# A hybrid encoder layer on 8 cores: new order of the input projections, six PSUM banks for a tile's gates, square roots by Ln and Exp

### Which function is being tuned?

```python
# x: (8, 2048, 1024) float32; D_FF 2816, 8 heads of 64, chunks of 64 frames
def rmsnorm(x, g):
    return x * lax.rsqrt(jnp.mean(x * x, axis=-1, keepdims=True) + EPS) * g

def rg_lru_group(xr, gr, conv_w, conv_b, wa, ba, wx, bx, lam):
    xc = causal_dwconv(xr, conv_w, conv_b)                 # width 4
    r = sigmoid(blockdiag(xc, wa) + ba)
    i = sigmoid(blockdiag(xc, wx) + bx)
    log_a = RG_C * r * jax.nn.log_sigmoid(lam)
    a = jnp.exp(log_a)
    mult = jnp.sqrt(-jnp.expm1(2.0 * log_a))               # sqrt(1 - a^2)
    bterm = mult * (i * xc)
    h = scan(h_t = a_t * h_(t-1) + bterm_t)
    return h * jax.nn.gelu(gr)

def chunk_attention_group(q, k, v, rel_bias):
    # every chunk attends to itself and 8 chunks back; softmax(q k / 8 + bias[rel]) v
    ...

mod = jax.nn.silu(c) @ ada_w + ada_b
sh1, sc1, g1, sh2, sc2, g2 = jnp.split(mod, 6, axis=-1)
h = modulate(rmsnorm(x, norm1_g), sh1, sc1)
xr, gr, q, k, v = split(h @ w_in)
y = concatenate([rg_lru_group(xr, gr, ...), chunk_attention_group(q, k, v, rel_bias)])
x = x + g1 * (y @ w_out)
h = modulate(rmsnorm(x, norm2_g), sh2, sc2)
ug, uv = jnp.split(causal_dwconv(h @ w_up, ffn_conv_w, ffn_conv_b), 2)   # width 3
x = x + g2 * ((jax.nn.silu(ug) * uv) @ w_down)
return rmsnorm(x, final_g)
```

### Which lines change?

- Tile 0 is projected in the order XR, K, Q, V, without its GATE groups and gates. Its GATE groups and gates, its square roots and its scan stand in the list of tile 1, behind the norm of tile 1.
- A tile's four GATE groups and eight gate matmuls form one block that is not cut by attention. It uses six banks in turn (0 to 3, 6, 7); its first use of banks 0 to 3 waits for the Exp passes that read the last scores, and the next scores wait until the block's last users of these banks were read out. Tile 0's first items use six banks too.
- The square root of the decay is exp(0.5 ln(.)), two passes of ScalarE in one table set with Exp. All tables are loaded by hand-placed loads: one ahead of each block, one behind it, and one at each end of the up projection.
- The first tap of the recurrent convolution moves from ScalarE to VectorE. Half of the shifts behind the first norm move from ScalarE to GpSimd. Of tile 0's projections the XR groups too are now read by ScalarE and VectorE in turn.
- c has a semaphore of its own; the other small parameters are waited for later. GATE's weights are loaded behind the attention tables, x of tile 1 waits for V's weights, and each load of x2t is two.
- The pieces of the modulation vector are spread otherwise. The reciprocal of the softmax stays on VectorE.

```diff
--- before.py
+++ after.py
...
@@ -20,6 +20,7 @@
 XR, GATE, Q, K, V = range(5)
+TABLES = {6: "natural_log_exp_and_others", 11: "gelu_apprx_tanh_and_others", 18: "silu_and_others"}
 def att_steps():
@@ -38,38 +39,59 @@
 BATCHES = [[b for b in range(N_ATT // 2) if ATT[2 * b]["qt"] == qt] for qt in range(4)]
+def inp(p, mc, t):
+    return ("I", p, mc, t)
+def gates(t):
+    out = [("tab", 11)]
+    for f in range(4):
+        out += [inp(GATE, f, t), ("R", t, f, 0), ("R", t, f, 1)]
+    return out + [("tab", 6)]
+def first_items():
+    out = [("xc", 0)] + [inp(XR, f, 0) for f in range(4)] + [inp(K, 0, 0), ("cv", 0, 0), inp(K, 1, 0), ("cv", 0, 1)]
+    out += [inp(K, 2, 0), ("cv", 0, 2), inp(K, 3, 0), ("cv", 0, 3)] + [inp(Q, mc, 0) for mc in range(4)] + [inp(V, mc, 0) for mc in range(4)]
+    return out
+def norm_items(t):
+    return [("N", t)] + [("h", t, kc) for kc in range(8)]
 def tile_items(s):
...
+    out = []
     if s == 1:
...
+        out += [("sq", 1, kc) for kc in range(8)] + norm_items(1) + [gates(0)] + [("ga", 0, f) for f in range(4)] + [("sr", 0)]
+        out += [("xc", 1), inp(XR, 0, 1), ("sc", 0, 0), inp(XR, 1, 1), ("sc", 0, 1), inp(XR, 2, 1), ("sc", 0, 2), inp(XR, 3, 1), ("sc", 0, 3)]
+        out += [("yr", 0, f) for f in range(4)] + [("M", 4)]
+    else:
+        out += [("yr", s - 1, f) for f in range(4)]
+        out += [("xc", s)] + [inp(XR, f, s) for f in range(4)]
+        if s == 2:
+            out += [("M", 7)]
+    if s < 3:
         out += [("sq", s + 1, kc) for kc in range(8)]
+    for mc in range(4):
+        out += [inp(K, mc, s), ("cv", s, mc)]
+    if s == 1:
+        out += [("M", 5)]
+    if s == 3:
+        out += [("M", 9)]
+    out += [inp(Q, mc, s) for mc in range(4)]
     if s == 2:
...
+        out += [("M", 8)]
+    out += [gates(s)] + [("ga", s, f) for f in range(4)]
+    out += [inp(V, 0, s), ("sr", s)] + ([("N", s + 1)] if s < 3 else [])
+    nxt = [("h", s + 1, kc) for kc in range(8)] if s < 3 else []
+    for mc in range(1, 4):
+        out += [inp(V, mc, s), ("sc", s, mc - 1)] + nxt[2 * mc - 2:2 * mc]
+    out += [("sc", s, 3)] + nxt[6:]
+    if s == 1:
+        out += [("M", 6)]
+    if s == 3:
+        out += [("M", 10), ("M", 11)]
     return out
 def out_items():
...
@@ -100,16 +127,16 @@
         cum += share[n]
-        while at < len(items) and (done < total * cum / sum(share) or not WEIGHT.get(items[at][0], 0)):
-            done += WEIGHT.get(items[at][0], 0)
-            out.append(items[at])
+        while at < len(items) and (done < total * cum / sum(share) or not weigh(items[at])):
+            done += weigh(items[at])
+            out += items[at] if isinstance(items[at], list) else [items[at]]
             at += 1
     out += [("hs", 0, kc) for kc in range(8)] + [("M", 0), ("M", 1)] + [("ha", 0, kc) for kc in range(8)]
-    out += tile_items(0) + [("et",)]
+    out += [("tab", 0)] + first_items() + [("tab", 1), ("et",)]
     for s in (1, 2, 3):
@@ -130,10 +157,37 @@
 def by_act(e):
-    return e[0] in ("R", "N", "S") or (e[0] == "I" and (e[1] == GATE or (e[3] == 0 and e[1] != XR and e[2] % 2 == 1)))
+    return e[0] in ("R", "N", "S") or (e[0] == "I" and (e[1] == GATE or (e[3] == 0 and e[2] % 2 == 1)))
 BYA = [by_act(e) for e in RING]
 CNT = [sum(1 for m in range(n + 1) if BYA[m] == BYA[n]) for n in range(len(RING))]
+def banks():
+    bank, prev, front, after = [], [], [], {}
+    last, block, turn, nb = {}, False, 0, 0
+    used = set()
+    for i in SEQ + [("S", 3)]:
+        if i[0] == "tab":
+            block, turn = i[1] in (11, 0), 0
+        elif i[0] == "A":
+            after[i[1]] = sorted(used)
+            used = set()
+            nb += 1
+        elif i[0] in WEIGHT:
+            b = (0, 1, 2, 3, 6, 7)[turn % 6] if block else 6 + turn % 2
+            turn += 1
+            n = len(bank)
+            bank.append(b)
+            prev.append(last.get(b))
+            front.append(nb if b < 4 else 0)
+            last[b] = n
+            if b < 4:
+                used = {m for m in used if bank[m] != b} | {n}
+    return bank, prev, front, after
+BANK, PREV, FRONT, AFTER = banks()
 def build_program():
...
@@ -308,13 +363,18 @@
     def ring_bank(e):
-        return 6 + ENT[e] % 2
+        return BANK[ENT[e]]
+    def shifted(h, t):
+        h.wait_ge(h1, 4 * t + 4)
+        h.wait_ge(h1p, 4 * t + 4)
     def tile(t):
     def sp_program(h):
-        h.dma_start(out=p_c, in_=cT[:, :]).then_inc(prm_in, 16)
+        h.dma_start(out=p_c, in_=cT[:, :]).then_inc(c_in, 16)
         def load_x(t):
@@ -325,16 +385,20 @@
         for t in (1, 2, 3):
-            h.wait_ge(h1, 8 * t)
+            if t == 1:
+                h.wait_ge(win_in[V], 16)
+            shifted(h, t - 1)
             load_x(t)
         def load_x2t(t):
-            h.dma_start(out=x2t[t % 3][:], in_=x_v[:, :, t * 512:(t + 1) * 512]).then_inc(x2_in[t % 3], 16)
-        filled(h, ("I", GATE, 3, 3))
+            for i in range(2):
+                h.dma_start(out=x2t[t % 3][:, 4 * i:4 * i + 4, :], in_=x_v[:, 4 * i:4 * i + 4, t * 512:(t + 1) * 512]).then_inc(x2_in[t % 3][i], 16)
+        filled(h, ("I", V, 3, 3))
         load_x2t(0)
         h.wait_ge(yr, 16)
+        h.wait_ge(hl, 16)
         load_x2t(1)
@@ -374,10 +438,11 @@
         h.dma_start(out=wxbd[:], in_=wx_bd[:, :]).then_inc(wg_in, 16)
-        for p in (K, Q, V, GATE):
+        for p in (K, Q, V):
             h.dma_start(out=winb[p][:], in_=win_v[:, :, p * 512:(p + 1) * 512]).then_inc(win_in[p], 16)
         h.dma_start(out=Etab[:], in_=tbias.rearrange("h p n -> p h n")).then_inc(tab_in, 16)
+        h.dma_start(out=winb[GATE][:], in_=win_v[:, :, GATE * 512:(GATE + 1) * 512]).then_inc(win_in[GATE], 16)
         def issue_a(i):
...
@@ -421,11 +486,20 @@
                 issue_a(e[1] + 1)
-            elif what == "h" and e[1] == 3 and e[2] == 7:
-                h.wait_ge(h1, 32)
-                for i in range(2):
-                    h.dma_start(out=wout[i][:], in_=wout_v[:, :, i * 512:(i + 1) * 512]).then_inc(wout_in[i], 16)
+            elif what in ("h", "ha") and e[2] % 2 == 1:
+                t, kc = e[1], e[2]
+                h.wait_ge(xn, 8 * t + kc + 1)
+                if t == 0 and kc == 1:
+                    emptied(h, ("M", 0))
+                    emptied(h, ("M", 1))
+                elif kc == 1:
+                    filled(h, ("N", t))
+                h.tensor_scalar(hb[t % 2][:, kc, :], xt[:, kc, :], sh1[:, kc:kc + 1], None, ALU.add).then_inc(h1p, 1)
+                if t == 3 and kc == 7:
+                    shifted(h, 3)
+                    for i in range(2):
+                        h.dma_start(out=wout[i][:], in_=wout_v[:, :, i * 512:(i + 1) * 512]).then_inc(wout_in[i], 16)
             elif what == "O":
@@ -466,8 +540,10 @@
             n = ENT[e]
-            if n >= 2:
-                emptied(h, RING[n - 2])
+            if PREV[n] is not None:
+                emptied(h, RING[PREV[n]])
+            if FRONT[n]:
+                h.wait_ge(ex, 2 * FRONT[n])
         def mod_piece(e):
...
@@ -500,6 +576,8 @@
                     emptied(h, ("I", p, 3, g["qt"]))
+            for n in AFTER[b]:
+                emptied(h, RING[n])
             for k in (2 * b, 2 * b + 1):
@@ -662,11 +740,10 @@
     def act_program(h):
-        h.wait_ge(prm_in, 192)
+        h.preload_act_table_set(TABLES[11])
+        h.wait_ge(c_in, 16)
         h.activation(p_tmp, p_c, AF.Tanh, scale=0.5).then_inc(a_pre, 1)
-        h.activation(p_cl, p_lam, AF.Exp, scale=-1.0).then_inc(a_pre, 1)
-        h.wait_ge(a_pre, 2)
-        h.activation(p_cl, p_cl, AF.Ln, bias=1.0).then_inc(a_pre, 1)
+        h.preload_act_table_set(TABLES[6])
         def shift1(t, kc):
@@ -700,25 +777,30 @@
                 root(e, rstd[:], rs1, t)
-            elif what in ("h", "ha"):
+                if t == 0:
+                    h.wait_ge(prm_in, 176)
+                    h.activation(p_cl, p_lam, AF.Exp, scale=-1.0).then_inc(a_pre, 1)
+                    h.wait_ge(a_pre, 2)
+                    h.activation(p_cl, p_cl, AF.Ln, bias=1.0).then_inc(a_pre, 1)
+            elif what == "tab" and e[1] in TABLES:
+                h.preload_act_table_set(TABLES[e[1]])
+            elif what in ("h", "ha") and e[2] % 2 == 0:
                 shift1(e[1], e[2])
                     h.activation(yr_all[:, mc, tile(t)], bank(ring_bank(e)), AF.Gelu_apprx_tanh).then_inc(ring_a, 1)
+                elif p == XR:
+                    if mc == 1:
+                        h.wait_ge(cy, 1)
+                    h.activation(xr[:, mc, 8:520], bank(ring_bank(e)), AF.Copy).then_inc(ring_a, 1)
                 elif p == Q:
                     h.activation(vr[t % 3][:, mc, :], bank(ring_bank(e)), AF.Copy).then_inc(ring_a, 1)
-            elif what == "cv":
-                t, f = e[1], e[2]
-                emptied(h, ("I", XR, f, t))
-                if t:
-                    h.wait_ge(hs, 4 * (t - 1) + f + 1)
```

(62 more changed lines are left out.)

### What does the profiler show before the change?

The page is one execution under the profiler, slowest core; times in us unless marked ns, Lnnn a source line. Parts: engine busy times, 40 slices in busy tenths (PEclk is TensorE's granted clock), DMA queues, the critical chain, the costliest instruction groups (busy, mean ns, idle before and its releaser), DMA issues.

```text
span 1006.0 us, 12796 instructions; the slowest of 8 cores (993.4 to 1006.0 us)
## 1 busy us (share of the span) xinstructions
PE 833.4 (83%) x4416; PEld 365.0 (36%) x4416; DVE 527.2 (52%) x570; ACT 413.9 (41%) x516; POOL 251.3 (25%) x197
## 2 busy tenths in 40 slices
PE   0267456849768887799888999999999999999994
PEld 0122122314333333233333444444444444444442
DVE  0254416576463745235577777777777773131333
ACT  0444412645546463424446454444445442121121
POOL 4005130105202010233262433344333331000001
PEclk9888758979987998899999999999999999999998
DMA  9999080132225020551495453221222104022422
GB/s 172 158 191 135 10 156 3 28 99 42 43 43 84 1 43 1 174 182 64 147 161 122 92 100 71 42 42 25 39 42 43 22 1 167 1 101 68 168 84 84
DMA packets 49679, 81.75 MB, mean 81 GB/s; under 512 B 4432, under 2 KB 25296, under 8 KB 49616
## 3 DMA queue, kind: packets, MB, share of 16 engines
q0 software_dynamic: 25552, 38.83, 24.9%
q1 hardware_dynamic: 24064, 42.10, 13.0%
HBM read 102.97 MB, written 16.78 MB: 119 GB/s over the span
## 4 chain that ended last, share of the span: by engine, by line
PE 71%; DVE 12%; ACT 6%; issue 5%; DMA 4%; SPq 1%; DVEq 1%; ACTq 0%; POOLq 0%
PE psum L598 29%; PE psum L638 15%; PE psum L492 10%; PE psum L591 4%; DVE rden L908 3%; PE psum L517 3%; PE psum L530 2%; DVE xt L843 2%; PE psum L511 2%; DMA prm<-fcb 1%; PE psum L534 1%; PE psum L494 1%; DVE t_B L895 1%; DMA ada<-ada_w 1%; DVE t_A L874 1%
## 5 line engine op out<-in xcount | busy, mean ns | idle before, releaser
L598 PE MATMUL psum<-h,uring 128*128 128x512 bf16 x1408 | 306.2, 380 | 4.1 <-DVE ca L935 2.8
L598 PEld LDWEIGHTS psum<-h,uring 128*128 128x128 bf16 x1408 | 138.0, 98 | 172.2 <-issue 7.8
L492 PE MATMUL psum<-hb,winb 128*128 128x512 bf16 x512 | 136.8, 422 | 40.6 <-ACT t_A L730 11.4
L772 ACT ACTIVATE ca<-psum,prm 128x1024 f32<-128x1024 f32 x88 | 106.0, 1204 | 150.6 <-PE psum L598 146.1
L638 PE MATMUL psum<-gbuf,wdt 128*128 128x512 bf16 x704 | 156.7, 379 | 0.0
L449 POOL TENSOR_TENSOR gbuf<-ca,ca 128x1024 bf16<-128x1024 f32 x44 | 103.6, 2357 | 200.2 <-DVE ca L935 200.2
L933 DVE SCALAR_TENSOR_TENSOR ca<-psum,prm,ca 128x1023 f32<-128x1023 f32 x88 | 112.9, 1283 | 69.5 <-ACT ca L772 69.5
L935 DVE SCALAR_TENSOR_TENSOR ca<-psum,prm,ca 128x1022 f32<-128x1022 f32 x88 | 112.9, 1282 | 9.2
L745 ACT ACTIVATE pbuf<-psum 128x1024 bf16<-128x1024 f32 (+1 forms) x112 | 72.6, 699 | 103.8 <-PE psum L517 103.6
L638 PEld LDWEIGHTS psum<-gbuf,wdt 128*128 128x128 bf16 x704 | 68.9, 98 | 82.9
L492 PEld LDWEIGHTS psum<-hb,winb 128*128 128x128 bf16 x512 | 50.7, 105 | 116.6 <-issue 75.5
(11 more groups left out here) (97 smaller groups left out, 774.0 us busy)
## 6 DMA issues: line engine op xcount, KB each, us to landing
ada<-ada_w POOLq DMA_DIRECT2D x12, 1024.0 KB, 10.6
uring<-wup POOLq DMA_DIRECT2D x22, 512.0 KB, 5.2
xt<-xT SPq DMA_DIRECT2D x16, 512.0 KB, 8.8
x2t<-xT SPq DMA_DIRECT2D x4, 2048.0 KB, 11.8
x2d<-x2t SPq DMA_DIRECT2D x32, 256.0 KB, 4.4
x2f<-x2d SPq DMA_DIRECT2D x32, 256.0 KB, 5.2
outT<-x2f SPq DMA_DIRECT2D x32, 256.0 KB, 3.0
wdt<-wdn POOLq DMA_DIRECT2D x8, 704.0 KB, 8.3
```

Source lines behind the costliest of these rows:

```text
L492: ins = h.matmul(bank(ring_bank(e)), winb[p][:, kc, mc * 128:(mc + 1) * 128], hb[t % 2][:, kc, :], start=kc == 0, stop=kc == 7)
L598: ins = h.matmul(bank(4 * part + t), uring[f % NU][:, kc, part * 128:(part + 1) * 128], h2[:, kc, t * 512:(t + 1) * 512], start=kc == 0, s ...
L772: h.activation(ca[:], banks2(b0), AF.Identity, bias=p_fcb[:, cidx:cidx + 1], scale=p_fcw[:, cidx * 3 + 2:cidx * 3 + 3]).then_inc(ci, 1)
```

### How long did it take before?

| | |
|---|---|
| time, median of 3 runs | 1007.81 us (1006.92 to 1017.3) |
| profiled execution: its time | 1007.56 us |
| span of its slowest core (core 7); all cores | 1006.0 us; 993.4 to 1006.0 us |
| granted TensorE clock, core 7; all cores | 0.934; 0.934 to 0.954 |
| busy of the span: TensorE (PE), VectorE (DVE), ScalarE (ACT), GpSimd (POOL) | 833.4, 527.2, 413.9, 251.3 us |
| chain that ended last: PE, DVE, ACT, issue, DMA | 71%, 12%, 6%, 5%, 4% |

### Did it help?

Change in run time: +2.3%.

The changed kernel takes 1030.04 us (1029.46 to 1030.76), against 1008.6 us (1006.92 to 1017.3) of the kernel before beside it. The ratio is 1.0227, with a 95% interval of 1.0179 to 1.0276; it is taken from the fast executions alone, so it is not exactly the quotient of the two medians, 1.0213. The kernel is slower, by 1.8% to 2.8%; a gain of 5% was forecast.

What follows compares the result with a forecast made beforehand. Up to about 412 us hand-overs, not an engine, were taken to bound the kernel, then TensorE, full with the FFN products. Gains of 9 + 17 + 12 + 10 + 2 = 50 us took 1007.8 to 958 us, range 938 to 982.

Steps and rivals of the forecast that it cites:

- the weave of three tiles: Tiles 1 to 3: some 15 of 23 table loads go, 19 us of ScalarE; less new stops and VectorE passes, 10 us net.
- The wait for ada_w: Wait of 11.8 us between two neighbouring pieces of the modulation vector goes, as they now lie far apart: 12 us.
- Tile 0: From first projection to first scores: XR, K, Q, V run through, scores near 87 us; 17 us gained beyond the start's 9.
- The start: Before the first projection: squares need only x, shifts are split between ScalarE and GpSimd; projection at 45 us, 9 us gained.
- x2t: The 10.04 us wait for this load stays mostly, though the load is split, as two ada_w pieces precede it: 2 us gained.
- The way to the other side: Gate block holds back attention, VectorE becomes the limit, last ada_w load shares x2t's queues: 1020 us; chance of slower 0.02.

### Why was the prediction wrong?

The kernel became slower by two parts of the change, of about the same size. The main cause is the new order of the items in tiles 1 to 3: the gates and GATE groups in one block ahead of V, with square roots and scan behind it, and the four convolutions in a row behind the XR groups. With that order put back (the block's six banks and the hand-placed table loads went with it) and the rest left as changed, the kernel took 1010.98 us beside 1006.67 of the kernel before, 1.0041 where the changed kernel has 1.0227: the order costs 1.9%, some 19 us. The second cause is the place of the last pieces of the modulation vector, the first tap of the convolution on VectorE and the shifts on GpSimd. With two pieces moved ahead of V, and tap and shifts back on ScalarE, the kernel took 993.51 us, 0.9868: another 1.7%, some 17 us. What is left then of the change, the start, tile 0 without its gates, the order of the transfers and the roots by Ln and Exp, makes the kernel faster by 1.3%, 13 us.

By the intervals of these ratios each of the two steps is known to about half a percent (an estimate), so which is the larger is not shown, and the second was measured only on top of the first. Only with both put back was the kernel faster than before. Which part of the order costs what is not shown either: a kernel that kept the convolutions in a row and the eight gate matmuls in their block, but had the GATE groups behind V, the pieces apart and tap and shifts on ScalarE, came to 1.0022.

- **The order (forecast: the weave of three tiles gains 10 us by fewer table loads).** This step failed: the new weave does not gain 10 us, it costs some 19. The saving is there, as a table is loaded 12 times instead of 31 and ScalarE's work fell from 414 to 377 us. In the changed kernel's trace the four Ln and four Exp passes of tile 0's square roots run in turn with no load between them (120.84 to 125.89 us), Gelu and Tanh of a block behind one load (173.35 us), and the whole up projection with its Silu behind one (555.7 to 857.0 us). But ScalarE was not what ended last: the kernel that took 993.51 us loads a table 24 times. In tiles 2 and 3 no engine is full, and 95.1 and 88.0 us became 114.9 and 104.1 us, with VectorE busy for 50% of them. What the old order had given, as the traces read, was time for the chain of the next tile: VectorE scans and scales for it, and the last shift ends that chain. The edit shows the price of the order as a whole, not of this chain alone. In the kernel before, the last two shifts for tile 3, first fence, were done at 308.8 us, and behind V TensorE still had the GATE groups, so it came to tile 3 at 325.48 without a wait for them, second fence:

```profile
307.38 1.38 ACT L676 ACTIVATE hb<-xt,prm 128x512 bf16<-128x512 f32 x2 [2.58 <-DVE xt L843]
```

```profile
305.62 2.36 PE L492 MATMUL psum<-hb,winb 128*128 128x512 bf16 x8
309.92 1.90 PE L492 MATMUL psum<-hb,winb 128*128 128x512 bf16 x8
318.46 6.16 PE L492 MATMUL psum<-hb,winb 128*128 128x512 bf16 x16
325.48 3.62 PE L492 MATMUL psum<-hb,winb 128*128 128x512 bf16 x16
```

  In the changed kernel square roots and scan start later, nothing of the projection is left behind V, and TensorE waits for the last shift, 7.5 us ahead of tile 2 and 7.75 ahead of tile 3. The 16 matmuls behind the second wait take 5.85 us where others of that tile take 3.56. With the old order neither wait is there. The timeline of TensorE in the changed kernel, where a wait stands in brackets:

```profile
321.56 2.18 PE L570 MATMUL psum<-winb,hb 128*128 128x512 bf16 x9
328.22 0.46 PE L589 MATMUL psum<-qr,kr 64*128 64x512 bf16 x4 [4.48 <-DVE vr L954]
328.62 1.25 PE L595 MATMUL psum<-Etab,ident_bf 128*128 128x512 bf16 x4
337.61 2.72 PE L568 MATMUL psum<-hb,winb 128*128 128x512 bf16 x6 [7.75 <-POOL hb L497]
```

  At the block's end ScalarE first has to finish the last Tanh, load a table and do four Exp before it comes to the softmax for which TensorE waits (timeline of ScalarE in the changed kernel):

```profile
396.07 0.69 ACT L812 ACTIVATE t_C<-psum,prm 128x512 f32<-128x512 f32 x1
396.77 1.28 ACT L786 ACT_TABLE_LOAD   x1
398.07 2.93 ACT L816 ACTIVATE t_A<-t_A,prm 128x512 f32<-128x512 f32 x4
400.91 1.26 ACT L831 ACTIVATE pbuf<-psum 128x512 bf16<-128x512 f32 x2
```

  So a table load sits on the path here. Moving the four GATE groups alone back behind V gave 0.8%: the waits for the last shift went, and waits of 13.6 and 10.2 us at the blocks came. Undoing the block alone, with the convolutions still in a row, gave 0.3%, and the convolutions alone, with the block still there, 0.1%, neither clear of noise; both gave 1.9%. So each seems to hide the other. With the block undone alone, the gate matmuls wait for the read-out of K behind the convolutions (31.0 us); with early convolutions alone, the two waits for the last shift, 15.0 us together, stay.

- **The wait for ada_w (forecast: 11.8 us gone).** It went, and two came: 6.1 us in tile 2 and 13.7 us ahead of the output projection, since the last two pieces stand next to each other and share one buffer, and since the issue of the other load stands in GpSimd's queue behind its new shifts (the piece ahead of it ran at 208.7 us, the issue at 222.5). The forecast named the last two pieces, but saw in them only a reason why 8 of the 10 us of waiting for x2t would stay. In the trace the 13.7 us are most of the 16 by which tile 3 grew; yet pulling the pieces apart alone gave only 0.35%, within the noise, as 6.8 us of other waiting appeared in the same place. Beside the old order, and with tap and shifts back, it is part of the 1.7%: 9.5 us came in tile 3, where a wait of 14.1 us for ada_w went, and 8.7 ahead of tile 2. How the 1.7% divides between the pieces, the tap and the shifts was not measured.

- **Tile 0 (forecast: scores at 87 us, 17 us gained beyond the start's).** The scores start at 89.0 us, but this is the wrong mark. In the kernel before the norm and the shifts of tile 1 and the square roots and scan of tile 0 are done when the scores start, and the forecast took off only the GATE groups and gates. The mark that holds the same work on both sides is the first XR group of tile 2: 230.4 before, 222.7 after, 8 us, where the forecast's terms for the start, tile 0 and the first wait for ada_w come to 38.

- **The start (forecast: the first projection at 45 us).** It starts at 50.65 instead of 53.75: 3 us instead of 9. The parameters were not what ended last. The sums wait for the last load of shift columns until 42.9 us and end at 43.9, where they ended at 43.7 before. Behind them GpSimd's four shifts take 6.2 us, where ScalarE's four beside them take 2.6, and TensorE waits 6.8 us instead of 10.1: that is the 3 us.

- **x2t (forecast: 2 us).** This term was too small: from the output to the up projection 108.1 us became 100.5, and the 10.04 us of its load left the chain.

- **The way to the other side** was described in part as it came, with 1020 us: the block that holds attention back and the last load of ada_w. VectorE did not become the limit, and the two loads come from two queues, that of ada_w from GpSimd's and that of x2t from SyncE's. This way was given a chance of 2%, and nothing in the forecast asked what the moved groups had covered. The collision told below the forecast did not have at all.

Some 8 us of tile 1 are lost to a collision of VectorE and GpSimd. The change puts GpSimd's eight squares of the next x right ahead of the convolutions. The timelines of VectorE and of GpSimd in the changed kernel:

```profile
140.75 0.69 DVE L952 CAST kr<-psum 128x512 bf16<-128x512 f32 x1 [1.56 <-PE psum L568]
141.36 8.05 DVE L961 TENSOR_SCALAR t_A<-xr,prm 128x512 f32<-128x512 bf16 x1
149.53 1.62 DVE L964 SCALAR_TENSOR_TENSOR t_A<-xr,prm,t_A 128x512 f32<-128x512 bf16 x2
```

```profile
141.11 8.01 POOL L471 TENSOR_TENSOR hb<-xt 128x512 bf16<-128x512 f32 x8
```

A pass that takes 0.54 us elsewhere ends 0.3 us after the last of eight squares. TensorE waits 8.8 us for the read-out of K behind it. In tile 2 the same pass met the second half of the squares and took 3.77 us. In the kernel before the same squares ran from 143.41 us on, while VectorE was idle or read PSUM; its convolution met only their end:

```profile
147.47 0.69 DVE L859 CAST xr<-psum 128x512 bf16<-128x512 f32 x1 [5.24 <-PE psum L492]
149.13 0.69 DVE L859 CAST xr<-psum 128x512 bf16<-128x512 f32 x1 [0.96 <-PE psum L492]
149.74 3.10 DVE L874 SCALAR_TENSOR_TENSOR t_A<-xr,prm,t_A 128x512 f32<-128x512 bf16 x2
```

With the squares held back until the convolutions were done, the changed kernel took 1021.99 us beside 1007.84, 1.0142: 0.85%, some 8.5 us, back. The old order alone does not take this collision away: with it two passes that take 1.6 us elsewhere took 9.96 us in tile 1 and 9.99 in tile 2, and 10.56 in the kernel that took 993.51 us. Whether the squares held back would gain there was not run. The kind of operation does not decide: the first tap, with one tensor input in SBUF, stood for 8.05 us, and the second tap, with two, for 8.45 us when the first was on ScalarE. Read-outs from PSUM that ran during the squares (at 147.47 and 149.13 us above) kept their 0.69 us. Why VectorE stands still is not shown. Nor does a pass stand for the whole run each time: in tile 2 of the kernel before the eight squares ran from 231.53 us for 9.81 us, and two passes of VectorE from 234.77 us took 2.78 us.

### What carries over to other kernels?

Where no engine is full, an order of work is itself the resource: before moving a group of matmuls, ask which chain of another engine ran under it, and compare the two kernels at a mark that has the same work behind it on both sides. Two faults in an order can hide each other, so undo them together as well as alone (0.3% and 0.1% alone, neither clear of noise, 1.9% together). Saved work on an engine that is 41% busy need not gain anything, and a block that batches it may put a table load right onto the path (1.28 us at 396.77 us). The longest wait of a trace is not yet a cause: 13.7 us of waiting for one load gave 0.35% when it alone was taken away.

### What did the runs show of the hardware?

- One instruction of VectorE stood for a whole run of GpSimd's back-to-back squares, not for one: 8.05 us, where the eight squares took 8.01. The same is seen in the kernel with the first tap back on ScalarE, 8.45 us for a pass with two tensor inputs, and with the convolutions placed as before, 9.96 us for two passes that take 1.60 or 1.61 elsewhere. In tile 2 of the kernel before it is not: 2.78 us for two such passes, and 9.81 for the squares.
- In the changed kernel GpSimd's shift of 128x512 from float32 to bf16 by a column of scalars took 1.55 us at least, 1.56 in the median and 2.44 at most, its square of such a tile 1.03 to 1.06 us.
- Behind a table load of 1.28 us the next activation started at once in two places: 396.77 + 1.28 = 398.05, next start 398.07, and behind an automatic one in the kernel before 308.78 + 1.28 = 310.06, next start 310.08.
